# Hybrid decoder layer on 8 cores: six dense units ahead of the delta stage, all second-half block systems inside it, swapped banks for two products, four gate units among the q units

### What does this kernel compute?

```python
h = rmsnorm(x, n_mix)
proj = h @ w_in
sc_b, sc_c, sc_x, qkv_pre, a_raw, b_raw, z, gate_a, gate_b = split_columns(proj)
conv_out, sc_buf = causal_dwconv(sc_c * sc_x, sc_buf, sc_w)
y_a = sc_b * conv_out
y_b, gdn_buf, gdn_s = gdn_mixer(qkv_pre, a_raw, b_raw, z, ...)
merged = jax.nn.sigmoid(gate_a) * (y_a @ w_a) + jax.nn.sigmoid(gate_b) * (y_b @ w_b)
x = x + merged @ w_o
...
# inside gdn_mixer, for each chunk of tokens and each of 8 heads
a_kk = beta[..., :, None] * jnp.einsum('bnhid,bnhjd->bnhij', k, k) * dec_strict
sol = lax.linalg.triangular_solve(a_kk, rhs, left_side=True, lower=True, unit_diagonal=True)
nu = u_c - jnp.einsum('bhcd,bhde->bhce', w_c, s)
o = jnp.einsum('bhcd,bhde->bhce', qd_c, s) + jnp.einsum('bhij,bhje->bhie', aqk_c, nu)
s = jnp.exp(gl_c)[..., None, None] * s + jnp.einsum('bhcd,bhce->bhde', kd_c, nu)
```

### What does the change do?

It makes six units ahead instead of four and evicts four of them in the projection stage; units 4 and 5 reuse the halves of units 0 and 1. No step of the second-half systems is left in the projection stage, and the delta stage takes eleven steps a chunk instead of ten. The products "nu" and "ds" of a chunk use banks 0 and 2 instead of 2 and 0, and the last chunk takes over the banks in two steps. Four gate units ("GA") go between Z and q; the sums of the squares of q come correspondingly later.

```diff
--- before.py
+++ after.py
@@ -214,7 +214,7 @@
 
 
 SYS_BYTES = 9216
-AHEAD_UNITS, RELOADED, SCALED = 4, 3, 2
+AHEAD_UNITS, RELOADED, SCALED = 6, 3, 4
 
 
 class Flow:
@@ -262,7 +262,7 @@
         dve.tensor_tensor(self.sums[:, use, :], self.half(use)[:, 0:OW], rstd[:, O_AT:O_END], ALU.mult).then_inc(self.d_free, 1)
 
     def half(self, use):
-        return self.two[use // 2][:, 256 * (use % 2):256 * (use % 2) + 256]
+        return self.two[use // 2 % 2][:, 256 * (use % 2):256 * (use % 2) + 256]
 
 
 class NextNorm:
@@ -1284,7 +1284,6 @@
 A_SLOTS = 4
 BLK = 32
 POOL_SPLITS = 13
-SUB_FIRST = 2
 
 
 class ProjectInputs:
@@ -1509,7 +1508,6 @@
                     pool.tensor_tensor(a_buf[:, i % A_SLOTS, :, :], const("upto").unsqueeze(1).broadcast_to([P, NT, P]),
                                        per_token[:, 0, i, 0:NT].unsqueeze(2).broadcast_to([P, NT, P]), ALU.mult).then_inc(lu_ready, 1)
             flow.substitute(pool, b_early[:, :, :], 0, range(BLK - 1))
-            flow.substitute(pool, flow.b_late[:, :, :], 1, range(SUB_FIRST))
             pool.wait_ge(own_h, 1)
             pool.wait_ge(own_x, 1)
 
@@ -1615,6 +1613,8 @@
             a, b = own_span(OWN_UNITS[0][0])
             for m in range(AHEAD_UNITS):
                 pe.wait_ge(late.loaded[m], 16)
+                if m >= 4:
+                    pe.wait_ge(flow.d_free, m // 2 * 2 - 2)
                 for k in range(KC):
                     mm = pe.matmul(flow.half(m)[:, 0:b - a], late.sb[:, m, k, :], own["h"][:, k, a - Q_AT:b - Q_AT], start=k == 0, stop=k == KC - 1)
                 mm.then_inc(flow.dense_done, 1)
@@ -1802,10 +1802,12 @@
 HEAD_GROUPS = H // HG
 RAW_AHEAD = 8
 QN = P + TAIL
-OWN_UNITS = [("Z", i) for i in range(KC)] + [("q", h) for h in range(H)] + [(n, i) for i in range(KC) for n in "CXB"] \
-    + [(n, i) for n in ("GA", "GB", "A") for i in range(KC)]
+EARLY_GATES = KC // 2
+OWN_UNITS = [("Z", i) for i in range(KC)] + [("GA", i) for i in range(EARLY_GATES - 2)] \
+    + [("q", 0), ("GA", EARLY_GATES - 2), ("q", 1), ("GA", EARLY_GATES - 1)] + [("q", h) for h in range(2, H)] \
+    + [(n, i) for i in range(KC) for n in "CXB"] + [("GA", i) for i in range(EARLY_GATES, KC)] + [(n, i) for n in ("GB", "A") for i in range(KC)]
 assert len(OWN_UNITS) % RAW_AHEAD == 0
-SUMS_AT = KC + H + 3
+SUMS_AT = KC + EARLY_GATES + H + 3
 BANK_USES = OWN_UNITS[:SUMS_AT] + [("qsum", i) for i in range(4)] + OWN_UNITS[SUMS_AT:]
 GATES = [use for use, (what, _) in enumerate(BANK_USES) if what in ("Z", "GA", "GB")]
 PARTS = 4
@@ -1853,7 +1855,7 @@
 
     both("load", 0)
     order.extend(("evict", 0, 0, n) for n in range(AHEAD_UNITS))
-    sub = list(range(SUB_FIRST, BLK - 1))
+    sub = list(range(BLK - 1))
 
     def substitute(count):
 
@@ -1891,11 +1893,13 @@
     for t in range(NT):
         last = t == NT - 1
         if last:
-            both("start", t)
+            both("start", t, 0)
         if t == 0:
             fill(START_PIECES, 1)
         both("kt", t)
         fill()
+        if last:
+            both("start", t, 1)
         both("T", t, BLK_LEVEL)
         if last:
             both("eg", t)
@@ -1932,7 +1936,7 @@
                 both("T", t, k)
                 fill()
         if not last:
-            substitute(10)
+            substitute(11)
         if t == NT - 2:
             both("mask", t + 1)
         both("nu", t)
@@ -2093,7 +2097,7 @@
         def turning(names):
             return [(n, i % len(banks)) for i, n in enumerate(names)]
 
-        self.sets = [Units(s, f"a{g}", turning(start + steps + ["nu", "ds"]), banks), Units(s, f"b{g}", turning(late), banks)]
+        self.sets = [Units(s, f"a{g}", turning(start + steps) + [("nu", 0), ("ds", 2)], banks), Units(s, f"b{g}", turning(late), banks)]
         self.loaded = [s.sem(f"loaded{p}_g{g}") for p in range(2)]
         self.x_loaded = [s.sem(f"x_loaded{p}_g{g}") for p in range(2)]
         for name in ("x_zeroed", "lu_ready", "dec_masked", "bdec_ready", "bk_ready", "x_started", "resid_ready", "st_ready", "qd_ready",
@@ -2221,7 +2225,7 @@
 
 
         use_of = {"dense": lambda k: k // PARTS, "qsum": lambda k: k}
-        banks_of, last_on, lent = [("n", None)] * 2 + [("d", None)] * 2, {"n": [0, 1], "d": [2, 3]}, True
+        banks_of, last_on, lent = [("n", None)] * 2 + [("d", None)] * 2 + [("n", 1)] * 2, {"n": [0, 1, 4, 5], "d": [2, 3]}, True
         n_waits, lent_from = {}, {}
         for step in order:
             name, t, g, k = step
@@ -2389,7 +2393,7 @@
                     pe.matmul(n_bank[0:n, 0:HG * n], mask("after", t), d.flat("lu", t, n), start=True, stop=True).then_inc(N.done, 1)
                 elif name == "start":
                     before, hb = d.units(t - 1)
-                    for b in range(3):
+                    for b in ((0, 1), (2,))[k]:
                         pe.wait_ge(before.free[b], (hb + 1) * before.bank_per[b] + 1)
                         pe.sem_inc(U.free[b], 1)
                 elif name == "kk":
```

### What does the profiler show before the change?

How to read it: one execution, slowest core, us unless ns; L and a number is a source line. 1 busy time by engine, 2 the same in 40 slices (tenths; PEclk the granted TensorE clock), 3 DMA queues, 4 the chain that set the end, 5 groups by cost and what they waited for, 6 DMA issues and landing times. The chain is left out here.

```text
span 1444.5 us, 25372 instructions; the slowest of 8 cores (1436.4 to 1444.5 us)
## 1 busy us (share of the span) xinstructions
PE 1378.0 (95%) x10003; PEld 1335.6 (92%) x10003; DVE 852.6 (59%) x1617; ACT 519.1 (36%) x941; POOL 574.1 (40%) x509
## 2 busy tenths in 40 slices
PE   3999999999999999999989999998999999999997
PEld 3999999999999999999989898998889978999997
DVE  7864765748476675847576767774766653332211
ACT  5524333333334333343474766411242135212001
POOL 1245665656566565657445222087420012000000
PEclk9999999999999999999999999999999999999999
DMA  7001101111110111111210343474856652489980
GB/s 211 16 30 59 59 30 59 59 45 44 59 59 30 59 45 44 59 59 40 77 49 15 98 101 98 103 221 149 253 155 191 201 149 84 132 268 330 330 284 16
DMA packets 95925, 157.88 MB, mean 109 GB/s; under 512 B 25536, under 2 KB 62784, under 8 KB 95808
## 3 DMA queue, kind: packets, MB, share of 16 engines
q1 hardware_dynamic: 95808, 156.26, 34.5%
HBM read 140.64 MB, written 15.59 MB: 108 GB/s over the span
## 5 line engine op out<-in xcount | busy, mean ns | idle before, releaser
L503 POOL TENSOR_TENSOR ffn_w_lo<-g_w_raw,ffn_w_hi 128x512 fp32r<-128x512 f32 x217 | 289.3, 1343 | 245.8 <-ACT ffn_w_hi L883 242.4
L754 PE MATMUL ffn_bank<-ffn_h,ffn_w_hi 128*128 128x396 f32 x592 | 203.0, 343 | 0.0
L753 PE MATMUL ffn_bank<-ffn_h,ffn_w_hi 128*128 128x396 f32 x592 | 202.3, 342 | 0.1
L755 PE MATMUL ffn_bank<-ffn_h,ffn_w_lo 128*128 128x396 f32 x592 | 202.4, 342 | 0.0
L883 ACT ACTIVATE ffn_w_hi<-g_w_raw 128x512 fp32r<-128x512 f32 x217 | 134.1, 628 | 152.1 <-PE ffn_bank L755 49.4
L1137 DVE SCALAR_TENSOR_TENSOR g_x<-ffn_bank,g_x 128x396 f32<-128x396 f32 (+1 forms) x372 | 170.3, 526 | 8.8 <-PE ffn_bank L202 6.6
L2526 PE MATMUL two_bank<-own_h,late_late_raw 128*128 128x136 f32 (+2 forms) x832 | 123.2, 295 | 7.5 <-DVE dlt_gate L2676 7.2
L200 PE MATMUL prj_bank<-prj_h,prj_w_hi 128*128 128x396 f32 (+1 forms) x384 | 127.0, 331 | 0.8 <-DVE prj_h L1711 0.8
L201 PE MATMUL prj_bank<-prj_h,prj_w_hi 128*128 128x396 f32 (+1 forms) x384 | 124.3, 324 | 0.0
L202 PE MATMUL prj_bank<-prj_h,prj_w_lo 128*128 128x396 f32 (+1 forms) x384 | 124.0, 323 | 0.0
L2526 PEld LDWEIGHTS two_bank<-own_h,late_late_raw 128*128 128x128 f32 x832 | 108.2, 195 | 10.9 <-issue 8.4
(11 more groups left out here) (343 smaller groups left out, 3091.0 us busy)
## 6 DMA issues: line engine op xcount, KB each, us to landing
late_late_raw<-in_w_in SPq DMA_DIRECT2D x56, 512.0 KB, 4.6
g_w_raw<-in_ffn_w_gate SPq DMA_DIRECT2D x22, 512.0 KB, 4.7
g_w_raw<-in_ffn_w_down SPq DMA_DIRECT2D x22, 512.0 KB, 4.4
g_w_raw<-in_ffn_w_up SPq DMA_DIRECT2D x21, 512.0 KB, 4.4
g_w_raw<-in_w_in SPq DMA_DIRECT2D x17, 512.0 KB, 5.6
scratch_kv<-prj_out SPq DMA_DIRECT2D x16, 528.0 KB, 3.0
fin_w_ring<-in_ffn_w_gate SPq DMA_DIRECT2D x16, 512.0 KB, 19.2
fin_w_ring<-in_ffn_w_up SPq DMA_DIRECT2D x16, 512.0 KB, 19.7
```

What stands on the lines that cost most here:

```text
L503: pool.tensor_tensor(lo, self.source(g, pair, name), hi.bitcast(F32), ALU.subtract).then_inc(self.lo_done, 1)
L753: pe.matmul(out, w_hi[:, kc, :], hi, start=first and kc == 0, stop=False, skip_group_check=True)
L754: pe.matmul(out, w_hi[:, kc, :], lo, start=False, stop=False, skip_group_check=True)
L755: mm = pe.matmul(out, w_lo[:, kc, :], hi, start=False, stop=kc == KC // 2 - 1, skip_group_check=True)
```

### How fast was the old version?

| what | before |
| --- | --- |
| median of three runs | 1469.2 us (1448.93 to 1573.66) |
| the profiled execution | 1446.29 us, span of its slowest core 1444.5 us |
| spans of the 8 cores | 1436.4 to 1444.5 us |
| PE (TensorE matmul) busy | 1378.0 us, 95% of the span |
| DVE (VectorE) busy | 852.6 us, 59% |
| POOL (GpSimd) busy | 574.1 us, 40% |
| ACT (ScalarE) busy | 519.1 us, 36% |
| mean granted TensorE clock, slowest core | 0.992 |

### What was expected?

TensorE was taken to bound the kernel where the change acts; -4.4 - 2.6 - 5 + 2.1 + 0.5 = -9.4 us took the profiled 1446.3 us to 1437, set at 1440 for upward scatter, range 1428 to 1470.

### Did it help?

Slower: a run takes 0.87% more time than it did.

The kernel became slower. Over 18 runs of each, the median is 1458.65 us after and 1448.26 us before; the ratio of the times is 1.0087, 95% interval 1.0061 to 1.0113. The prediction was 1440 us, range 1428 to 1470: the median lies inside the range, but on the other side of the kernel before.

A forecast was written before the change was run, and what follows sets the result against it.

The forecast's parts named there:

- The step that failed: Delta stage: loads of the first systems and reloaded weights are wanted a microsecond or two sooner, plus 0.5 us.
- The start of the stage: Start of the delta stage: TensorE's 6.4 us gap becomes about 2, minus 4.4 us; full clock after it, minus 2.6.
- The waits for the state update: Delta stage, key transposes: seven waits, 5.5 us, for the state update to release their bank; swapped banks give minus 5.
- The end of the stage: End of the delta stage: eight fill pieces (3.94 us) no longer cover the last normalisation; about 2.1 us given back.
- The slower side: Stage change follows TensorE's end, emptied end drops the clock, early loads awaited: about 1453 us; chance of slower 0.04.

### Why was the prediction wrong?

The main cause of the measured outcome, 1.0087, is the part "six units ahead". It alone, put on the kernel before, gives 1.0087 (1.0048 to 1.0127), and the whole change with four units ahead gives 0.9981 (0.9946 to 1.0015). It works through the weight reloads (a weight slot is loaded again for a later unit when its unit is done): the twelfth of the 64 units is reached two units earlier, while its weights come in a row of seven loads of 512 KB that take 11.3 us to land where five took 9.6. TensorE waits 5.5 us on the slowest core and then runs at a granted clock of 0.50 for some 17 us. With these seven loads cut to 64 KB and nothing else changed no core waits for a load, and the time is 0.9983 (0.9936 to 1.0030) of that before. With four of the seven issued later, so that three are in flight together, most of the loss is gone (1.0018, 0.9988 to 1.0048) but core 0 still waits 3.3 us: a unit reached this early finds its load late with three in flight as well.

- **The step that failed** is the term "the loads of the first systems and of the reloaded weights are wanted a microsecond or two sooner: plus 0.5". The direction was right, the size was not: on core 0 it was 5.5 us of wait and half clock behind it, and the way from the start of the delta stage to its third chunk took 18.9 us longer than before, where a core without that wait took 2.9 us longer. The forecast gave no working for the term. The page gives a landing time of 4.6 us as the median of all these loads; in this stretch it was 9.6 us before the change. There the twelfth unit began 15.0 us after its load was issued and the tenth 8.0 us after it: two units ahead bring the want 7 us forward, not one or two, and 8.0 is less than 9.6.
- **The start of the stage.** The forecast said that a gap of 6.4 us would become 2 and that a slow-clock stretch would vanish, minus 7.0 us. On core 0 it did: 1.69 us, and 7.65 us for four units in place of 10.18. But the gap was not on every core. Seven of the eight had 1.7 us and full clock there: on core 2 the four units ahead end at 996.89 and TensorE resumes at 998.59. The page shows the slowest core, and what made it slowest was taken for the rule. With its gap gone the next slowest core, at 1441.9 us, would have set the time in that execution: an estimate of 2.6 us of gain, not 7.0. The gap is real all the same: with the bank swap alone, which leaves the projection stage as it was, five of eight cores had 2.9 to 6.7 us of it, the two slowest cores the most. After the change no core has more than 1.8 us.
- **The waits for the state update.** They went, all 5.5 us, as forecast, and the gain was given back in full: with the bank swap alone the kernel took 1.0005 (0.9964 to 1.0046) of the time before. TensorE then waits in one piece for VectorE, which is late behind the filters of two q units: 2.7 us on core 2, followed by about 12 us at half clock. That clock costs 5.4 us: with the seven loads cut to 64 KB two cores have the same 2.3 us wait, and the second chunk takes 26.5 us on the one that keeps its clock (1034.86 to 1061.37) and 31.9 on the one that loses it (1033.29 to 1065.22). The sum had no term for what a wait taken away turns into.
- **The end of the stage.** With eight pieces of units fewer left to cover the last normalisation, 2.1 us of the gain were forecast to be given back; the gap is 3.1 us in place of 0.9. The gap was right, the clock behind it had no term: the next stage's first 10 us have a granted clock of 0.74 on core 0, 2.5 us more.
- **The slower side** was named (early loads awaited, clock lost at the emptied end) and given 1453 us and a chance of 0.04 of over 2%. Its mechanism was nearly the one that came; the clock behind the waits for a load was the part left out of it.

The Trainium skill, "TensorE: Matmul & The Clock Gate", "Part 1: The HAM clock gate", describes two states of the clock, 1.2 GHz when the engine has been idle and 2.4 GHz when busy. The windows of the kernel after agree on the two levels: between 996 and 1100 us the granted clock of a 2 us window is 0.50 or 1.00 on all its cores, and in between only where a change falls into the window. They don't agree that a busy engine is at the higher one: core 2 worked at 0.50 for 13 us with next to no pause. The Trainium skill, "DMA: Bandwidth & Descriptors", "Issuing engines are not separate DMA queues", says that all DMAs share the same 16 engines and interleave. The trace agrees that they interleave: on core 0 the seven loads, issued one after the other within 8.4 us, each took 10.4 to 12.3 us to land at a DMA share of 0.98, and the first was no quicker (11.3 us).

Left open: whether the change without the six units is faster than the kernel before (its interval, 0.9946 to 1.0015, holds 1, but five of its ten runs took 1439.3 to 1441.9 us, and the shortest of 30 runs of the kernel before beside it took 1443.6), whether the whole change with the old banks would be, which wasn't tried, and why the waits for the two v loads near 1012 us (2.8 us on core 0) came and went between the runs, which also leaves open how much of core 0's 18.9 us they hold.

### What carries over to other kernels?

When work is moved ahead of a stage, ask which loads fed it: the consumers behind it reach their data earlier by just that much, and the time to landing must be read from that stretch, with the loads that will be in flight together. Before taking a gap out of the slowest core, look whether the other cores have it, and in more than one execution. And count a removed short wait as gain only after looking at what the engine runs into next: here waits of 1.0 and 1.7 us were followed by 3 to 4 us of half clock on four of eight cores, and one of 2.3 us by 7 to 14 us on all eight cores of the kernel after.

### What did the runs show of the hardware that was not expected?

One wait of 2.3 us was enough to lose the clock for long. The windows of core 2 of the kernel after, around its single wait for the inverse (TensorE resumes at 1045.97):

```profile
1044.00:1046.00 2.00, 0.03 (x1) 0.06 (x2) 1.90 (x7) 0.00 (x0) 0.86 (x2) 0.83 1.09 275
1046.00:1048.00 2.00, 1.98 (x11) 1.59 (x12) 1.94 (x5) 0.73 (x2) 0.00 (x0) 0.50 1.03 276
...
1058.00:1060.00 2.00, 2.00 (x16) 2.00 (x15) 0.86 (x4) 0.00 (x0) 0.39 (x1) 0.75 0.40 92
```

The clock is at 0.50 from 1046 until about 1059 although TensorE is busy all the time. But the length of the wait doesn't decide it. With the seven loads cut to 64 KB, core 2 waits the same 2.3 us before 1048.69 and keeps its clock:

```profile
1046.00:1048.00 2.00, 0.38 (x3) 0.14 (x2) 1.97 (x5) 0.18 (x2) 1.50 (x3) 1.00 0.96 379
1048.00:1050.00 2.00, 1.06 (x11) 0.87 (x11) 1.88 (x6) 0.63 (x2) 0.00 (x0) 1.00 0.05 18
```

while the seven other cores lose it for 10 to 14 us. With four of the seven loads issued later, the wait is 1.6 us on cores 0 and 2; core 0 loses its clock and core 2 doesn't. In the kernel before every core waits 1.7 us for the state update in the second chunk; cores 1, 3 and 7 then have half clock for 3 to 4 us, core 0 has it only after its next wait (1.0 us, for the inverse), and the four others keep full clock. The time at half clock differs too: about 5 us after the 6.4 us gap of the kernel before, 13 us after the 2.3 us wait. What decides either, the runs don't show.
